# Earlier issue of the conditioning weights, a later gate for a weight unit, and h without VectorE, in a conditioned conv block on eight cores

**Trace summary.** One profiled execution on the slowest core, in us unless ns is written; L12 is line 12 of the kernel. 1 busy time (PEld: TensorE's weight loads), 2 busy tenths in 40 slices (PEclk: granted clock), 3 DMA queues, 4 the chain that ended last, 5 costly groups with the idle time before them and its releaser, 6 DMA issues.

```text
span 941.4 us, 13253 instructions; the slowest of 8 cores (936.0 to 941.4 us)
## 1 busy us (share of the span) xinstructions
PE 892.4 (95%) x4476; PEld 404.3 (43%) x4476; DVE 465.7 (49%) x697; ACT 315.5 (34%) x485; POOL 44.8 (5%) x71
## 2 busy tenths in 40 slices
PE   3589999999999999999999999999999999999994
PEld 0133444444444444444444444444444444444453
DVE  3845645676656566646542221462224522235587
ACT  3554766555522222237741111101110011110264
POOL 0000000000000000000110000000000000000022
PEclk9689999999999999999999999999999999999997
DMA  8984389250647725284007112240122211110046
GB/s 258 285 212 124 84 152 176 58 102 23 179 117 252 214 91 157 68 197 117 0 1 135 34 34 46 45 78 5 31 45 45 45 34 34 34 34 1 1 155 204
DMA packets 29156, 91.94 MB, mean 98 GB/s; under 512 B 3233, under 2 KB 13729, under 8 KB 24866
## 3 DMA queue, kind: packets, MB, share of 16 engines
q1 hardware_dynamic: 23474, 59.13, 20.3%
q0 software_dynamic: 5184, 31.57, 19.0%
q10 hardware_dynamic: 432, 0.39, 0.1%
HBM read 105.73 MB, written 8.39 MB: 121 GB/s over the span
## 4 chain that ended last, share of the span: by engine, by line
PE 88%; DMA 5%; DVE 2%; ACT 2%; issue 1%; SPq 1%; DVEq 0%; ACTq 0%
PE ps L349 67%; PE ps L957 16%; DMA arena<-wada 5%; PE ps L647 3%; ACT arena L328 1%; PE ps L510 1%; DVE arena L335 1%; DVE arena L331 1%; ACT L328 1%; SPq L418 1%; PE ps L584 0%; PE ps L442 0%; SPq L364 0%; DVEq L139 0%; DVE arena L459 0%
## 5 line engine op out<-in xcount | busy, mean ns | idle before, releaser
L349 PE MATMUL ps<-arena 128*128 128x512 bf16 (+1 forms) x3044 | 671.3, 382 | 7.0 <-ACT arena L328 4.2
L349 PEld LDWEIGHTS ps<-arena 128*128 128x128 bf16 (+1 forms) x3044 | 299.2, 98 | 371.5 <-issue 17.2
L331 DVE TENSOR_TENSOR arena<-ps,arena 128x512 bf16<-128x512 f32 (+1 forms) x156 | 107.7, 691 | 309.5 <-PE ps L349 226.4
L335 DVE SCALAR_TENSOR_TENSOR arena<-ps,arena 128x512 f32<-128x512 f32 (+2 forms) x216 | 156.4, 729 | 94.9 <-PE ps L957 42.8
L328 ACT ACTIVATE arena<-arena 128x512 bf16<-128x512 f32 (+4 forms) x224 | 138.0, 649 | 166.5 <-DVE arena L335 92.1
L328 ACT ACTIVATE arena<-ps 128x512 f32<-128x512 f32 x110 | 65.2, 594 | 301.8 <-PE ps L349 301.4
L957 PE MATMUL ps<-arena 128*128 128x512 bf16 (+1 forms) x752 | 159.1, 368 | 0.0
L328 ACT ACTIVATE arena<-ps,arena 128x512 f32<-128x512 f32 (+1 forms) x125 | 81.9, 687 | 129.3 <-PE ps L349 118.2
L957 PEld LDWEIGHTS ps<-arena 128*128 128x128 bf16 x752 | 74.0, 99 | 79.5
L331 DVE TENSOR_TENSOR arena<-arena 128x512 f32<-128x512 f32 (+3 forms) x138 | 90.8, 678 | 29.1 <-ACT arena L328 15.9
L338 DVE SCALAR_TENSOR_TENSOR arena<-arena 128x1024 f32<-128x1024 f32 x48 | 58.0, 1220 | 9.6 <-DMA arena<-wada 8.7
(11 more groups left out here) (19 smaller groups left out, 46.5 us busy)
## 6 DMA issues: line engine op xcount, KB each, us to landing
arena<-wada SPq DMA_DIRECT2D x48, 512.0 KB, 6.5
arena<-w POOLq DMA_DIRECT2D x21, 1024.0 KB, 9.7
arena<-arena SPq DMA_DIRECT2D x64, 130.0 KB, 2.8
arena<-xc SPq DMA_DIRECT2D x8, 1024.0 KB, 9.9
arena<-xc SPq DMA_DIRECT2D x4, 2048.0 KB, 16.2
arena<-wd POOLq DMA_DIRECT2D x8, 768.0 KB, 6.8
outT<-arena SPq DMA_DIRECT2D x24, 256.0 KB, 2.6
arena<-w POOLq DMA_DIRECT2D x6, 512.0 KB, 9.9
```

Source lines behind the costliest of these rows:

```text
L331: sch.op(eng, lambda e: e.tensor_tensor(out=out, in0=in0, in1=in1, op=op), reads=reads, writes=writes)
L335: sch.op("dve", lambda e: e.scalar_tensor_tensor(out=out, in0=in0, scalar=scalar, in1=in1, op0=op0, op1=op1), reads=reads, writes=writes)
L349: fns.append(lambda e, lt=lt, rh=rh, i=i: e.matmul(bank[b], lhsT=lt, rhs=rh, start=(i == 0), stop=(i == n - 1)))
```

**Old kernel.**

- time, median of 3 runs: 940.73 us (940.08 to 943.42)
- profiled execution, its own time: 942.92 us
- its span, slowest core (of 936.0 to 941.4): 941.4 us
- TensorE matmul busy: 892.4 us, 95% of the span
- VectorE busy: 465.7 us, 49%
- ScalarE busy: 315.5 us, 34%
- GpSimd busy: 44.8 us, 5%
- DMA, first of 40 slices to the sixth: 258, 285, 212, 124, 84, 152 GB/s
- chain that ended last: DMA into the w_ada buffers: 5% of the span
- median from issue to landing, w_ada block of 512 KB: 6.5 us

**Task.**

```python
c_act = silu(c)
mod = c_act @ w_ada + b_ada
sh1, sc1, gt1, sh2, sc2, gt2 = split(mod, 6)
h = rmsnorm(x, norm1_g) * (1 + sc1) + sh1            # (2048, 1024)
p = h @ w_in                                         # conf_in | sc_in | gate_in
u = glu(conf_in + b_glu); u = dwconv31(u) + conf_dw_b
y_a = silu(layernorm(u)) @ conf_w_out + conf_b_out   # mixer A
g_b, g_c, v = split(sc_in, 3)
y_b = (g_b * dwconv3(g_c * v)) @ sc_w_out            # mixer B
ga, gb = split(sigmoid(gate_in + b_gate), 2)
x = x + gt1 * ((ga * y_a + gb * y_b) @ w_o)
h2 = rmsnorm(x, norm2_g) * (1 + sc2) + sh2
f_g, f_u = split(h2 @ w_gu, 2)
x = x + gt2 * ((silu(f_g) * f_u) @ w_down)
out = rmsnorm(x, final_g)
```

**Patch.** The pairs of w_ada get eight buffers in place of four; the new four lie where chunk 2 of x, the padded u and later temporaries are put afterwards. All pairs are issued by SyncE without waiting for a buffer, pairs 2 to 7 behind the load of chunk 1. GpSimd issues the second unit of w_in when the last block of pair 6 has landed, not that of pair 5. The four memsets of u's padding move behind that issue, as one of the new buffers covers them. In chunks 2 and 3, `in_h` runs on GpSimd for groups 1, 4 and 6 and on ScalarE for the others; before, it was ScalarE for 0, 3, 4 and 7, GpSimd for 1 and 5, and VectorE for 2 and 6.

```diff
--- before.py
+++ after.py
@@ -251,9 +251,10 @@
         t1 = [f32ap(M + O_T1 + i * 2048, TU) for i in range(2)]; B_t1 = [mbuf("t1_%d" % i, O_T1 + i * 2048, 2048) for i in range(2)]
         sig = [f32ap(M + O_SIG + i * 2048, TU) for i in range(2)]; B_sig = [mbuf("sig%d" % i, O_SIG + i * 2048, 2048) for i in range(2)]
         O_WADA, O_RS1, O_JUNK = 64768, 101632, 105728
-        NWR = 4
-        wada = [f32ap(M + O_WADA + i * 8192, 2048) for i in range(NWR)]
-        B_wada = [[mbuf("wada%d_%d" % (i, h), O_WADA + i * 8192 + h * 4096, 4096) for h in range(2)] for i in range(NWR)]
+        NWR = 8
+        O_WR = [M + O_WADA + i * 8192 for i in range(4)] + [O_X, O_X + 8192, M + 53376, O_U]
+        wada = [f32ap(o, 2048) for o in O_WR]
+        B_wada = [[xbuf("wada%d_%d" % (i, h), O_WR[i] + h * 4096, 4096) for h in range(2)] for i in range(NWR)]
         wada_sem = [[dsem("d_wada%d_%d" % (i, h)) for h in range(2)] for i in range(NWR)]
         cact = f32ap(O_CBF, 1024); B_cact = xbuf("cact", O_CBF, 4096)
         junk = [f32ap(M + o, 1024) for o in (O_JUNK, 49280)]; B_junk = [mbuf("junk%d" % i, o, 4096) for i, o in enumerate((O_JUNK, 49280))]
@@ -557,14 +558,14 @@
             def h_reads(r):
                 return [B_h[k][r] for k in range(KD)]
 
-            for jj in range(4):
-                sch.op("pool", lambda e, jj=jj: e.memset(upad[:, jj * UW: jj * UW + 32], 0.0), writes=[B_upad0[jj]])
             crit_load(0)
             crit_load(1)
             tok_x1 = load_x(1, 0)
             load_x(1, 1)
-            crit_load(2)
-            crit_load(3)
+            for k in range(2, KD):
+                tok = crit_load(k)
+                if k == 6:
+                    tok_c6 = tok
             sch.wait_tok("pool", tok_x1)
             load_half(0, 0)
             load_half(0, 1)
@@ -586,10 +587,6 @@
             for k in range(KD):
                 if k > 0:
                     crit_group(k)
-                if k + NWR < KD:
-                    tok = crit_load(k + NWR)
-                    if k + NWR == KD - 3:
-                        tok_c5 = tok
                 if k == 2:
                     for kk in range(4):
                         in_tmp(1, kk)
@@ -601,9 +598,11 @@
                 for kk in lag.get(k, ()):
                     in_h(1, kk, "dve" if kk == KD - 1 else "act")
                     stream(kk, 1)
-            sch.wait_tok("pool", tok_c5)
+            sch.wait_tok("pool", tok_c6)
             tok_w1 = load_half(1, 0)
             load_half(1, 1)
+            for jj in range(4):
+                sch.op("pool", lambda e, jj=jj: e.memset(upad[:, jj * UW: jj * UW + 32], 0.0), writes=[B_upad0[jj]])
             sch.wait_tok("sp", tok_w1)
             tok_x2 = load_x(2, 0)
             load_x(2, 1)
@@ -777,7 +776,7 @@
             def in_apply(r, ks=range(KD)):
                 for k in ks:
                     in_tmp(r, k)
-                    in_h(r, k, ("act", "pool", "dve", "act")[k % 4])
+                    in_h(r, k, "pool" if k in (1, 4, 6) else "act")
 
             u_unit(2, 0)
             u_unit(2, 1)
```

**Effect.** Run time went down by 0.63%.

The time falls from 940.73 us (five runs from 940.08 to 943.42) to 935.54 us (934.93 to 935.88). The ratio is 0.9937, with a 95% interval of 0.9925 to 0.9948: 5.2 us by the medians, 5.9 us by the ratio. In some executions the cores of one die show a lower granted clock and the time is 3 to 18% longer; every time and ratio here leaves these out.

The account below looks back on a forecast made before the run. The w_ada load bounds the first 57 us, then TensorE except where it waits for h of chunks 2 and 3; 3.6 + 1.6 + 1.6 + 0.4 = 7.2 us less gives 933.5 us, range 930 to 938.5.

Parts of the forecast that it names:

- Early issue adds no bandwidth; only the order counts.: From 40 to 50 us the DMA engines are full (share 1.02, 326 GB/s); issuing pairs earlier only decides what travels first.
- The gate: 3.6 us, with VectorE as the floor.: At the last w_ada pairs: gating the second w_in unit on pair 6 gains 3.6 us; VectorE's multiplies end by 52.8.
- Chunk 2: 1.6 us, as two h of 0.81 us leave VectorE.: Before chunk 2's products: the chain to the last h shortens by about 1.6 us of TensorE's 2.04 us wait.
- GpSimd and ScalarE have room: At chunks 2 and 3: both engines have room in these stretches for the h moved off VectorE; no size of its own.
- Chunk 3: 1.6 us.: At TensorE's 2.18 us wait for h of chunk 3: the shorter chain gives 1.6 us.
- Clock: 0.4 us.: In the 48 matmuls after the first h wait (12.21 us, partly at lower clock): a shorter pause gives back 0.4 us.
- The third unit comes late: Second w_in unit lands late, chained chunk 2 and third unit too; TensorE waits 8 to 10 us more, 943 us; slower 0.06.

Follow-up runs that it names:

- the three load changes: The changed kernel with the old engines for h: eight w_ada buffers, early issue and the gate on pair 6; ratio 0.9981, 1.8 us faster than before.

**Why the prediction was nearly right.**

The prediction said 933.5 us, 7.2 us less; measured were 935.54 us, inside its range and 5.2 us less by the medians. The main cause of the measured gain is two edits. Letting the load of the second w_in unit wait for w_ada pair 6 instead of pair 5 gave 2.7 us by itself (ratio 0.9971): VectorE, which multiplies the pairs, no longer waits for the last blocks. Taking h, the normalised input, of chunks 2 and 3 off VectorE gave 3.2 us by itself (0.9966). Both together, on the kernel with its four buffers, gave 0.9937, as the whole change did. The eight buffers and the early issue are not needed for it; with the old gate and the old h they made the kernel slower (1.002), by what they lost in its last 60 us.

- *Early issue adds no bandwidth; only the order counts.* Right. The DMA engines were full from 40 to 50 us before (share 1.02, 326 GB/s) and not fuller after (0.93, 314 GB/s). With early issue and the old gate, the last block of w_ada still came behind the unit: VectorE's last multiply waited for DMA on every core and started at 53.42 us in the median core, against 53.83 before and 51.28 with the gate alone. The first product on the second unit came 0.8 us earlier (58.80 in place of 59.64), where the cores of the execution before lie 3.4 us apart.
- *The gate: 3.6 us, with VectorE as the floor.* The mechanism was right: after the change the multiplies run back to back, and on the core shown the last one ends at 53.2 us, near the forecast floor of 52.8. The term was too large, for it was read from core 1, the slowest core of one execution. Its first product on the second unit started at 61.14 us before; the median of the cores was 59.64, and after the change 57.15. The gain is 2.5 us there. Core 1 itself won 3.8 us (61.14 to 57.33), core 0 only 1.5 (57.74 to 56.22): on core 1 TensorE had paused for 3.47 us and ran the next eight products in 3.57 us, at a granted clock of 0.50 (1.2 GHz), on core 0 in 1.89 at 1.00.
- *Chunk 2: 1.6 us, as two h of 0.81 us leave VectorE.* It gave 0.9 (12.56 to 11.65 us from the statistics to the first product). The step that failed is "GpSimd and ScalarE have room". VectorE's last product and ScalarE's last h each ended 1.4 us earlier behind the statistics (11.51 to 10.10 and 12.41 to 11.01 us); that is 0.2 us short of the forecast, as VectorE's sixth product took 1.10 us in place of 0.68. The other 0.5 us went because TensorE then waited for GpSimd, which ended at 11.33; on four of the cores TensorE started another 0.16 us later, which no run explains. GpSimd's two h that started beside VectorE's products took 2.02 and 2.23 us; the third, started after them, took 0.77, and those of the kernel before 1.04 to 1.07. The Trainium skill, "SBUF — State Buffer", section "SBUF: two separate sides", calls the port pair of GpSimd and VectorE an exclusive lock, where the loser waits for the whole instruction. GpSimd's two long operations fit that. VectorE's products fit it only in part: waiting out both, at 0.77 us each, would have added 1.5 us, and one product longer by 0.42 us was measured. The measurement decides.
- *Chunk 3: 1.6 us.* It gave 1.4 (9.32 to 7.88 us); here ScalarE's list ends last, before and after. With the four buffers kept it gave 1.2 (8.16); what the other 0.3 us come from is not shown.
- *Clock: 0.4 us.* In the median core the clock gave nothing: the granted clock behind chunk 2 was 1.00 on five cores before, and the 48 products took 10.52 us there before as after. The step became 0.3 us shorter because TensorE no longer waited for ScalarE ahead of the statistics of chunk 3. On the three cores where the clock had fallen, the 48 products behind the 2.04 us pause went from 12.21 us, with a mean granted clock of 0.83 in the ten microseconds that hold most of it on core 1, to 10.52 us at 1.00, full speed (2.4 GHz). That is 1.7 us on such a core and nothing on the others; cores 1 and 6, the two slowest before, are among the three.
- *The third unit comes late* (the case for 943 us). It happened in small: TensorE waited 1.92 us for weights on core 5 and 0.57 us on core 7, and not on the other six. Core 5 is the slowest core after.

So the terms by the median core are 2.5 + 0.9 + 0.3 + 1.4 = 5.1 us. The forecast of 7.2 us fits the two profiled executions, 942.92 and 935.88 us, which differ by 7.0; but it was taken off the median of 940.73, and the execution whose rows it used lay 2.2 us above that. The fit is luck in part: core 1 itself, whose rows were used, won 8.7 us (941.4 to 932.7), and after the change another core is the slowest.

**What to carry to other kernels.**

When the DMA engines are already full, look at what shares them with the transfer that the next engine waits for, and gate the transfer that is needed later; queueing the urgent one earlier did not protect it. Work moved to GpSimd is to be priced with VectorE busy beside it (2.02 and 2.23 us here, against 0.77 once its products were over), above all where it ends a chain, and each operation is to be read by itself: the mean of the three, 1.67 us, is a time that none of them took. A term read from the slowest core of one execution can be larger than what the change gives (3.8 us on core 1, 2.5 in the median); take the median of the cores, and subtract it from the time of an execution like the one that was read.

**What the runs showed that was not expected.**

The last 60 us, which no edit touches, differ from build to build. From the first statistics of the final norm to the end of the span, the median of the cores was 58.9 us before and with the gate alone, but 59.7 with the full change and with h alone, 60.4 with the three load changes and 60.6 with early issue alone. That is why early issue is ahead by 1.0 us at 113 us and still slower at the end. In that stretch, with the three load changes, core 0 shows one VectorE operation of 1.04 us, and GpSimd starting 0.03 us behind it:

```profile
923.79 1.04 DVE L336 SCALAR_TENSOR_TENSOR arena<-arena 128x256 f32<-128x256 f32 x1 [1.02 <-ACT arena L329]
...
923.82 1.59 POOL L332 TENSOR_TENSOR arena<-arena 128x256 f32<-128x256 f32 x2 [7.00 <-ACT arena L329]
```

Its counterpart on core 0 of the kernel before took 0.48 us, and GpSimd started 0.34 us behind it:

```profile
923.65 0.48 DVE L335 SCALAR_TENSOR_TENSOR arena<-arena 128x256 f32<-128x256 f32 x1 [1.02 <-ACT arena L328]
...
923.99 1.60 POOL L331 TENSOR_TENSOR arena<-arena 128x256 f32<-128x256 f32 x2 [7.30 <-ACT arena L328]
```

Part of the final norm runs on GpSimd, and every VectorE operation of the last 60 us that is more than 0.2 us longer than the shortest of its kind overlaps one of GpSimd's. There are eight such operations on each core before and with the gate alone, and nine on each core of the six other kernels; this one is the ninth. By that overlap GpSimd accounts for 0.56 us of the 0.8 to 1.7 us. Why GpSimd starts 0.3 us later beside it in two of the kernels, and where the rest goes, was not tested and stays open.

The cores, which all do the same work, lay 5.4 us apart before (936.0 to 941.4) and 2.3 us after.
